# Mixer A's first stage: four state copies moved in ScalarE's order, 1/rms of the second half ahead of the sigmoids, and another PSUM bank for one tile

**Profile.** The page is one execution under the profiler, slowest core; times in us unless marked ns, Lnnn a source line. Parts: engine busy times, 40 slices in busy tenths (PEclk is TensorE's granted clock), DMA queues, the critical chain, the costliest instruction groups (busy, mean ns, idle before and its releaser), DMA issues.

```text
span 3825.4 us, 64444 instructions; the slowest of 8 cores (3812.4 to 3825.4 us)
## 1 busy us (share of the span) xinstructions
PE 3711.0 (97%) x23953; PEld 1849.8 (48%) x23953; DVE 2531.6 (66%) x3167; ACT 1244.9 (33%) x2091; POOL 148.5 (4%) x279
## 2 busy tenths in 40 slices
PE   6999999999999999999999999999999999999998
PEld 3444455544444445544444444455444444445545
DVE  4888744454588846886569895554437886478835
ACT  3212322223355403554321223222233552055503
POOL 0000000000000000000000000000000000000000
PEclk9999999999999999999999999999999999999999
DMA  9435154446644485445773233434484446754464
GB/s 226 82 59 85 30 98 72 83 75 186 133 82 83 105 196 130 83 81 128 188 161 73 57 62 69 83 72 81 94 217 90 81 79 142 188 99 89 77 165 129
DMA packets 89183, 412.56 MB, mean 108 GB/s; under 512 B 9904, under 2 KB 25520, under 8 KB 62512
## 3 DMA queue, kind: packets, MB, share of 16 engines
q0 software_dynamic: 40624, 272.91, 40.2%
q1 hardware_dynamic: 27936, 83.66, 6.9%
q10 hardware_dynamic: 20320, 51.87, 3.6%
HBM read 620.38 MB, written 60.91 MB: 178 GB/s over the span
## 4 chain that ended last, share of the span: by engine, by line
PE 75%; DVE 13%; issue 6%; DMA 4%; ACT 1%; SPq 1%; DVEq 0%; ACTq 0%
PE PS L569 40%; PE PS L383 10%; PE PS L374 10%; DVE AR L1343 8%; DVE AR L1340 5%; PE PS L667 2%; PE PS L661 2%; DMA AR<-sa 2%; PE PS L384 2%; PE PS L831 2%; PE PS L637 1%; PE PS L737 1%; DMA oc<-AR 1%; PE PS L759 1%; PE PS L475 1%
## 5 line engine op out<-in xcount | busy, mean ns | idle before, releaser
L569 PE MATMUL PS<-AR 128*128 128x512 bf16 x8715 | 1921.2, 379 | 36.6 <-DVE AR L1340 30.9
L569 PEld LDWEIGHTS PS<-AR 128*128 128x128 bf16 x8715 | 840.4, 98 | 1041.0 <-issue 59.5
L1340 DVE TENSOR_TENSOR AR<-AR 128x512 bf16<-128x512 bf16 (+13 forms) x1261 | 1014.0, 827 | 330.2 <-ACT AR L1099 204.7
L1340 DVE TENSOR_TENSOR AR<-PS,AR 128x512 f32<-128x512 f32 (+10 forms) x840 | 577.6, 703 | 837.5 <-ACT AR L1099 299.6
L1343 DVE SCALAR_TENSOR_TENSOR AR<-AR 128x1137 f32<-128x1137 f32 (+6 forms) x954 | 928.8, 1014 | 87.1 <-ACT AR L1174 40.4
L383 PE MATMUL PS<-AR 128*128 128x512 bf16 x2672 | 711.8, 383 | 23.5 <-DVE AR L1340 12.5
L374 PE MATMUL PS<-AR 128*128 128x512 bf16 x2608 | 601.5, 382 | 31.8 <-DVE AR L1362 18.2
L384 PE MATMUL PS<-AR 128*128 128x81 bf16 (+2 forms) x2672 | 536.6, 201 | 0.0
L383 PEld LDWEIGHTS PS<-AR 128*128 128x128 bf16 x2672 | 261.4, 98 | 348.1 <-issue 35.4
L374 PEld LDWEIGHTS PS<-AR 128*128 128x128 bf16 x2608 | 246.8, 98 | 322.4 <-issue 37.9
L1174 ACT ACTIVATE AR<-AR 128x1137 f32<-128x1137 f32 x176 | 219.5, 1247 | 188.1 <-DVE AR L1340 179.1
(11 more groups left out here) (146 smaller groups left out, 1655.7 us busy)
## 6 DMA issues: line engine op xcount, KB each, us to landing
AR<-wb POOLq DMA_DIRECT2D x152, 1024.0 KB, 8.7
AR<-wb POOLq DMA_DIRECT2D x22, 2048.0 KB, 17.1
x_d<-AR ACTq DMA_DIRECT2D x80, 552.5 KB, 12.1
AR<-x_d SPq DMA_DIRECT2D x80, 552.5 KB, 5.8
AR<-wd POOLq DMA_DIRECT2D x24, 1408.0 KB, 13.2
AR<-wr POOLq DMA_DIRECT2D x48, 256.0 KB, 7.0
AR<-x SPq DMA_DIRECT2D x16, 552.5 KB, 8.0
AR<-wd POOLq DMA_DIRECT2D x8, 896.0 KB, 9.5
```

The costliest lines, as they stand in the source:

```text
L569: i = e.matmul(ps, lhs(k), rhs(k), start=fresh and k == 0, stop=k == n - 1, skip_group_check=True)
L1340: return D.done(e.tensor_tensor(out=out, in0=in0, in1=in1, op=op), *name)
```

**Starting point.**

- median of 3 runs: 3827.17 us (3826.94 to 3829.8)
- profiled execution: 3826.91 us, span 3825.4 us on core 3
- spans of the cores: 3812.4 to 3825.4 us
- PE busy: 3711.0 us, 97% of the span
- DVE busy: 2531.6 us, 66%
- ACT busy: 1244.9 us, 33%
- DMA share, slice 1 of 40 (95.6 us): 0.9, 226 GB/s
- DMA share, slice 2 of 40: 0.4, 82 GB/s

**Task.**

```
for l in range(2):
    xn = x * rsqrt(mean(x * x) + eps) * g                      # RMSNorm
    a_in, a_gate, g_u, g_v, c_b, c_c, c_h, p_in, gates = split(xn @ w_in[l])
    glu = a_in * sigmoid(a_gate)
    a, state = causal_dwconv(concat(past_conf, glu), conf_dw[l])   # 31 taps
    # state: the last 30 rows of glu per sequence, an output of the kernel
    u = gelu(g_u); v = layernorm(gelu(g_v)); mixed = u * (tril(W_s) v + b)
    ...                                          # mixers C and D, gates, w_o
    x = x + conv_ffn(rmsnorm(x))
y = rmsnorm(x)
```

**Patch.** In the matmuls of layer 0, the p halves of the first four tiles get their bank pair by number: 1, 0, 1, 0 where `pslot` gave 1, 1, 0, 1 (the square sums of the second half stand in pair 0). ScalarE makes 1/rms of the second half ahead of the two first sigmoids. `state_a` of groups 1, 2 and 3 moves behind the sigmoids of groups 2 and 3, behind the gelu of GV tile 5, and behind the 1/rms of LayerNorm, in both layers. The copy of V32[9] moves ahead of the last gelu of `gu`, in both layers. On VectorE, in layer 0, three normalised rows and the gate of group 0's second half come ahead of the first halves' products, and its remaining steps ahead of rows 3 to 8.

```diff
--- before.py
+++ after.py
@@ -374,9 +374,9 @@
                 i = e.matmul(ps[:, 0:512], lhs(k), rhs(k, o, o + 512), start=k == 0, stop=k == nk - 1)
             P.done(i, "q", *name)
 
-        def rest(name, o, nk, lhs, rhs, ready=None):
-
-            ps = pslot(*name)
+        def rest(name, o, nk, lhs, rhs, ready=None, bank=None):
+
+            ps = pslot(*name, bank=bank)
             for k in range(nk):
                 if ready is not None:
                     ready("p", k)
@@ -442,7 +442,8 @@
                     if g == 0:
                         square_sum("q", 15)
                 for g in range(4):
-                    rest(a_name(l, g), o, 16, tile_of(("A", 0, 0), g), xg, ready0 if g == 0 else None)
+                    rest(a_name(l, g), o, 16, tile_of(("A", 0, 0), g), xg, ready0 if g == 0 else None,
+                         bank=1 - g % 2)
                     if g == 0:
                         square_sum("p", 15)
             else:
@@ -929,24 +930,22 @@
 
             if l == 1:
                 rstd(st, o)
+            if l == 0:
+                rstd_0("p")
             sigm(0, "q")
             sigm(1, "q")
-            if l == 0:
-                rstd_0("p")
             sigm(0, "p")
             hist_a(0)
             sigm(1, "p")
             hist_a(1)
             state_a(0)
-            state_a(1)
             sigm_n(2, "q")
             sigm_n(3, "q")
             sigm_n(2, "p")
             sigm_n(3, "p")
             hist_a(2)
             hist_a(3)
-            state_a(2)
-            state_a(3)
+            state_a(1)
             if l == 1:
                 for i in range(4):
                     e.wait_ge(s.xt_landed[i], at["xt", 0, 1, 12 + i])
@@ -955,11 +954,14 @@
                 A.done(act(out=V32[jt][0:n, :], in_=pq("gv", l, jt)[0:n, :], func=AF.Gelu_apprx_tanh), "v", l,
                        jt)
                 free_q("gv", l, jt)
+                if jt == 5:
+                    state_a(2)
             e.wait_ge(s.dve_done, at["mv", l])
             j0 = toks(l)[0][0]
             A.done(act(out=RSV[:, j0:10], in_=MVV[:, j0:10, 1], func=AF.Ln, bias=EPSB))
             own()
             A.done(act(out=RSV[:, j0:10], in_=RSV[:, j0:10], func=AF.Exp, scale=-0.5), "rsv", l)
+            state_a(3)
 
             def hist_c(c):
                 e.wait_ge(s.hd_landed[c % 2], at["hd", l, c])
@@ -991,13 +993,14 @@
                 if kind == "gu":
                     for g in range(4):
                         for ph in "qp":
+                            if g == 3 and ph == "p":
+                                e.wait_ge(s.dve_done, at["v8", l])
+                                A.done(act(out=VT[9][0:81, :], in_=V32[9][0:81, :], func=AF.Copy), "vt8", l)
                             e.wait_ge(s.pe_done, at[ph, "gu", l, g])
                             a, b = (0, 512) if ph == "q" else (512, T)
                             src = pq("gu", l, g)[:, 0:512] if ph == "q" else pp("gu", l, g)[:, 0:593]
                             A.done(act(out=MIX[:, 4 + g, a:b], in_=src, func=AF.Gelu_apprx_tanh), "u", l, g, ph)
                             (free_q if ph == "q" else free_p)("gu", l, g)
-                    e.wait_ge(s.dve_done, at["v8", l])
-                    A.done(act(out=VT[9][0:81, :], in_=V32[9][0:81, :], func=AF.Copy), "vt8", l)
                     OVL.by([e.dma_start(out=ov_out[l], in_=V32[9][17:81, :])])
                 elif kind == "cc":
                     if c:
@@ -1444,15 +1447,23 @@
             gate_a(1, "q")
             if l == 0:
                 scale_x("p", range(8, 16))
+            if l == 0:
+                norm_rows("q", 0, 3)
+                gate_a(0, "p")
             scale_a(0, "q")
             glu_q(0)
             scale_a(1, "q")
             glu_q(1)
-            norm_rows("q", 0, 5)
-            gate_a(0, "p")
-            norm_rows("q", 5, 9)
-            scale_a(0, "p")
-            glu_p(0)
+            if l == 0:
+                scale_a(0, "p")
+                glu_p(0)
+                norm_rows("q", 3, 9)
+            else:
+                norm_rows("q", 0, 5)
+                gate_a(0, "p")
+                norm_rows("q", 5, 9)
+                scale_a(0, "p")
+                glu_p(0)
             norm_rows("q", 9, 12)
             gate_a(1, "p")
             norm_rows("q", 12, 16)
```

**Predicted.** The prediction took TensorE to bound the kernel, so its idle time counts: 8 + 8 + 3.6 + 2.5 + 1.5 - 2 = 21.6 us, shaded to 20, giving 3807 us, range 3800 to 3817.

**Effect.** Change in run time: -0.4%.

The kernel after the change takes 3814.52 us, the one before 3827.17 us (medians). The ratio is 0.996, 95% interval 0.9945 to 0.9976 (the two medians by themselves give 0.9967): faster, by 12.65 us where 20 were forecast, inside the stated range of 3800 to 3817 us. Executions in which the cores of one die ran at a lower granted clock are left out of every ratio and of the medians of the experiments.

A forecast was written before the change was run, and what follows sets the result against it.

The forecast's parts named there:

- The second p tile 8 us earlier, at 54 us: Layer 0: with the next tile in the sums' pair and Ln behind the squares, start about 54 instead of 62.06 us.
- The hold of ScalarE by the store: Second state copy waits 21.48 us for a store, delaying a sigmoid; removing TensorE's waits gains 4.2 + 3.8 = 8.0 us.
- two restarts: Slow matmul starts behind long TensorE waits, put at 1.2 us each; three were counted in all, 3.6 us.
- a small wait: Small TensorE waits behind late glu products, 3.5 us in all, of which the forecast took 2.5 us as gain.
- A slow start behind each long wait: Matmuls behind three long waits began at 0.58 and 0.59 us, later 0.38; estimated 1.2 us each, 3.6 us gain.
- The V copy, 1.5 us: The earlier V copy was to remove perhaps 1.5 of 3.1 us of waits.
- New waits for the normalised rows: TensorE arrives 9 us earlier at tiles reading normalised rows, VectorE only some 4 us earlier: about 2 us lost, estimated.
- The late weight block: DMA stays full to about 100 us, so the second weight block may land late; sum shaded to 20 us.
- the forecast's 21.6 us: Sum of all terms over both layers, 8 + 8 + 3.6 + 2.5 + 1.5 - 2, before shading to 20 us.
- the 8 us and the 8 us: Two added gains: the second p tile's earlier start, 8 us, and the sigmoid waits of both layers, 8.0 us.
- The way to a slower kernel: Store over 20 us between gelus holds GV tiles in both layers, late weight block eats gain: 3836 us; slower 0.02.

**Why the prediction held in direction and range, and where it was mis-sized.**

The main cause of the 12.65 us: two waits in a row bound TensorE in mixer A of layer 0, the second of them also in layer 1, and the change removes both. The first was for 1/rms and the gate product, 8.0 to 9.0 us before the second p tile on every core. The second was ScalarE's: its second state copy waited for the store of the first to land (14 to 21 us on seven cores), and the sigmoids of groups 2 and 3, which TensorE needs to get its PSUM back, stood behind it. With the bank numbers, the early 1/rms and VectorE's new order alone, and the state copies where they were, the first wait went and the ratio was 0.9997 (0.9982 to 1.0011): the tile started 8 us earlier and TensorE then stood 7 to 9 us for the late sigmoid, with the first GV tile at 112.6 us (mean of four cores) where the kernel before had 111.8. Moving the state copies alone gave 0.9984 (0.9966 to 1.0002). Both together gave 0.996: the first GV tile at 101.2 us, and in layer 1 63.2 us from the first A tile to GV on every core instead of 67.9 on the mean. The input came no earlier: the last block of x was scaled at 53.8 us before and 53.6 after. By core means the sum closes: 111.8 - 101.2 = 10.6 us in layer 0, 67.9 - 63.2 = 4.7 us in layer 1, less 2.1 us lost in the rest of the kernel, is 13.2 us, and the mean span fell from 3820.1 to 3806.9 us.

- **The second p tile 8 us earlier, at 54 us.** Right as a mean: the second p tile moved from 64.1 to 56.1 us. Wrong as the fixed date of 54 us: the tile follows the last block of x, 2.5 us behind its scaling, and that ended between 51.9 and 56.0 us by core. On core 3, from which the forecast was read, it ended at 51.9 us before and 55.4 after, so the tile gained 4.5 us there, not 8.
- **The hold of ScalarE by the store, 4.2 us in layer 0 and 3.8 in layer 1.** The mechanism was right; the size was read from the one core that paid most. In layer 0 only two of eight cores stood for the sigmoid before (4.2 and 2.8 us). From the second p tile to GV the forecast net was 4.2 + 2.4 for two restarts + 1.3 for a small wait - 2 for new ones = 5.9 us; core 3 gained exactly that (52.1 to 46.2 us), the mean core 2.7 us (47.8 to 45.1). That core 3 met the number is luck: it had none of the new waits, and its slow start grew, as the next point says. In layer 1 the forecast was 6.2 us, core 3 gained 7.1 (70.3 to 63.2), the mean core 4.7, and one core, at 63.2 us before, nothing.
- **A slow start behind each long wait, 1.2 us each.** From the second p tile to the next q tile TensorE takes 12.76 us at full clock. Before it took 14.1 to 15.6 us on every core, so the slow start cost 1.3 to 2.8 us, 2.05 on the mean, more than the forecast had. After, six cores took 12.76 and lost nothing, but the two slowest, cores 3 and 6, had just stood 3.5 and 3.1 us for their last block of x and took 15.4 and 14.2: on core 3 the slow start was 1.3 us before and 2.6 after. Of the three slow starts the forecast had rows for two; behind the third, in layer 1, the first matmul took 0.38 us and the third 0.63. On the cores that set the time this part of the gain did not come.
- **The V copy, 1.5 us.** Wrong. TensorE's waits at the products with W_s, which read this copy, were 3.1 us for ScalarE and 2.1 for VectorE before, 1.2 and 4.1 after: the same 5.2 to 5.3 us under another name, because VectorE comes last there. With only this copy put back the kernel had a ratio of 0.9957 to the kernel before, with the whole change 0.996.
- **New waits for the normalised rows, 2 us.** Right in kind, too large: on the six cores with an early last block TensorE stood three times, 0.9 us in all, for VectorE's rows, and on the two others not at all. The late weight block for which the sum was shaded cost 1.4 us on the mean where it had cost 0.8.
- **What was credited to the bank.** The forecast gave the bank and the early Ln 8 us together. With the bank numbers taken out of the changed kernel the wait was 2.81 us instead of 1.10, so the bank adds 1.7 us once ScalarE and VectorE have their new order; the bank numbers without that order were not run, and by the end of the Ln in the kernel before (57.05 us, the tile at 62.06) could have brought up to 5.0 us, an estimate. Part of what the order brings is table loads. Before, ScalarE loaded a table three times around this Ln, for the first sigmoids, for the Ln and for the next sigmoid; now once behind it, at 1.28 us each. The Trainium skill, ScalarE: Activation LUTs, section "What ACT_TABLE_LOAD costs", states about 1283 ns for the load itself, and the trace agrees.
- **The sum.** On core 3 the forecast's 21.6 us became 21.6 - 3.5 (late x) - 1.5 (V copy) - 2.7 (rest of the kernel) + 0.9 (layer 1) = 14.8 us, its span's fall from 3825.4 to 3810.6. The metric is the slowest core: before it was a core that paid the hold in full (core 3), after the ones whose last x came latest (core 6 with 56.0 us, core 3 with 55.4). Shading the sum to 20 us was too little.
- **Not foreseen: that the parts depend on each other.** The forecast added the 8 us and the 8 us as if each stood alone. The store had landed between 94 and 100 us on seven of eight cores before, and at 95 to 99 us after, where the second p tile started 8 us earlier; so an earlier TensorE only waits longer for it. For the sum of the whole change this cost nothing, since both went together.
- **The way to a slower kernel.** The forecast feared a store of over 20 us between the gelus. The second store, issued at about 102 us, did take 12.9 to 16.5 us on six cores after the change, and it was still out of the way 3.7 us or more before the third copy. No copy waited.

Still open: the 2.1 us given back after GV (0.6 us in the rest of layer 0, 1.5 from layer 1's GV on). In the rest of layer 0 TensorE's waits grew from 33.4 to 35.6 us, before one group of matmuls (L570) for products of VectorE; from layer 1's GV on they are 27.8 us in both, so no wait explains the 1.5. Open too is the 7 us longer stretch from GV to layer 1 in the kernel whose first state store was issued with the second.

**What to carry to other kernels.**

When an engine waits for its own store to land before it reuses a staging buffer, everything behind that wait in its program hangs on a date that DMA sets (here 8 to 21 us after the issue); put the next use of the buffer as far behind as the longest landing in that stretch, not behind a count of instructions. Gains ahead of such a date are swallowed, so judge a change up front only with the later hold removed too. And read a wait on all eight cores before adding it to the sum: it was 4.2 us on the slowest core and none on six others.

**What was not expected of the hardware.**

- A store of 255 KB held the next copy for 14 to 21 us on seven cores of the kernel before, 21.48 us on core 3, whose DMA share was 1.02 from 50 to 90 us and 0.88 from 90 to 102. After 108 us, with the share down to 0.07 between 102 and 114 on core 3, the same store held a copy for 4.4 us at most. The share alone does not give the time: on core 4 the store issued at 82.8 us landed 8.1 us later, and its share over 74 to 102 us was 0.92, where the seven others had 0.88 to 0.94 and took 14.1 to 21.3 us. The Trainium skill, Perfetto Trace Analysis, section "DMA Instruction — HWDGE (DVE, Sync)", says that the semaphore update of a transfer follows the confirmed write, and that this can delay it surprisingly long when the target is HBM. No run here splits that delay from the queueing.
- But a store issued at 102 to 106 us is not always quick: in the kernel whose first state store was issued with the second, one issued at about 105 us held ScalarE for 12.7 to 16.0 us on three cores, and in the kernel after, one issued at about 102 us took 12.9 to 16.5 us to land on six cores and 3.1 and 3.3 us on the two others.
- The last block of x, issued by the same program, was scaled at dates from 51.6 to 61.4 us over the cores and runs, and the first GV tile followed it by 46.9 to 48.4 us on all eight cores of the kernel after.
- The granted clock fell with the idle time: on core 3 it was 0.93 over 50 to 120 us before and 0.95 after. Behind its 4.17 us wait at 102.78 us it was 0.50, the lower of the two levels (1.2 GHz), until 105.5 us and 1.00 from 105.8 on, and the first matmuls behind a gap of 4 us or more took 0.58 or 0.59 us where the others take 0.38. Behind 1.1 us after an otherwise busy stretch they took 0.38, but 0.58 where 3.1 or 3.5 us of waiting lay just before. The fall can also come late: on core 3 the first three matmuls behind the 3.54 us took 0.38, and those behind the next wait, of 1.1 us, 0.58 to 0.64.
